# Latent attention in fp32: four query tiles per batch, probabilities and values in high and low parts, summed 512 columns at a time

### What does this kernel compute?

```python
def blocked_attention(q, k, v):
    ...
    def one(qblk):
        s = jnp.einsum('bhqd,bhkd->bhqk', qblk, k).astype(jnp.float32) * scale
        p = jax.nn.softmax(s, axis=-1)
        return jnp.einsum('bhqk,bhkd->bhqd', p.astype(v.dtype), v)
```

### Which lines change?

A batch is now four query tiles. The loop goes in slots of one key tile: in a slot TensorE turns one key tile of the four query tiles (four blocks into one bank of 512 columns), runs at most one place, some pieces of the scores of coming tiles, and the sums of the previous slot's key tile. ScalarE copies the turned bank to fp32r (`pTh`), VectorE writes what is left of it (`pTl`); the values are kept as `vh` and `vl` in the same manner. Three fp32r products of 512 columns a key tile, with the value block as the stationary operand or weights, stand where one plain fp32 product of 128 columns per query tile and key tile stood. The scaling to sum 1 moves from VectorE to ScalarE, and the output is stored by batches of four tiles. Eight probability buffers replace two.

```diff
-                    if m >= 0:
-                        pe.wait_ge(copied_v, m + 1)
-                        pe.wait_ge(copied_a, 2 * m + 2)
-                        for k in range(KEYT):
-                            last = nc.tensor.matmul(g.psum[:, 7, 0:P], v[m // XT % 2][:, k, :], pT[:, cols(k)],
-                                                    start=(k == 0), stop=(k == KEYT - 1))
...
+                def sums(tile):
+                    n, k = divmod(tile, KEYT)
+                    s, b = n // 2 % 2, tile % 2
+                    pe.wait_ge(pl_set, tile + 1)
+                    if k == 0 and n:
+                        pe.wait_ge(o_set, n)
+                    for i, (w, p) in enumerate(((vh, pTh), (vl, pTh), (vh, pTl))):
+                        last = nc.tensor.matmul(g.psum[:, 7, :], w[s][:, k, :], p[b][:, :],
+                                                start=(k == 0 and i == 0), stop=(k == KEYT - 1 and i == 2))
+                    last.then_inc(summed, 1)
...
+                for slot in hd.SLOTS:                       # TensorE
+                    tile = hd.tile(slot)
+                    if tile is not None:
+                        turn(tile)
+                    if slot in hd.beside:
+                        place(hd.beside[slot])
+                    for n, c in hd.pieces.get(slot, ()):
...
+                        last = score(n, c)
...
+                    tile = hd.tile(slot - 1)
+                    if tile is not None:
+                        sums(tile)
...
+                for slot in hd.SLOTS:                       # ScalarE
+                    if hd.finished(slot) is not None:
+                        out(hd.finished(slot))
+                    tile = hd.tile(slot)
+                    if tile is not None:
+                        high_p(tile)
+                    if slot in hd.maxed:
+                        exponents(hd.maxed[slot])
+                    if slot in hd.scaled:
+                        normalise(hd.scaled[slot])
+                    if slot in hd.beside:
+                        place(hd.beside[slot])
...
+                for slot in hd.SLOTS:                       # VectorE
+                    if slot in hd.maxed:
+                        highest(hd.maxed[slot])
+                    if slot in hd.scaled:
+                        inverse(hd.scaled[slot])
+                    tile = hd.tile(slot)
+                    if tile is not None:
+                        low_p(tile)
+                    if slot in hd.beside:
+                        take(hd.beside[slot])
+                        low(hd.beside[slot])
```

The new steps on ScalarE and VectorE:

```diff
+                    nc.scalar.copy(pTh[tile % 2][:, :], g.psum[:, turn_bank(tile), :]).then_inc(ph_set, 1)
...
+                    nc.scalar.activation(prob[m % 8], prob[m % 8], ACT.Copy, scale=inv[:, 0:1]).then_inc(normed, 1)
...
+                    nc.vector.tensor_tensor(pTl[tile % 2][:, :], g.psum[:, turn_bank(tile), :],
+                                            pTh[tile % 2][:, :].bitcast(F32), ALU.subtract).then_inc(pl_set, 1)
...
+                        nc.vector.tensor_tensor(vl[b][:, t, :], taken[:, turn % 3, P:2 * P], vh[b][:, t, :].bitcast(F32),
+                                                ALU.subtract)
```

More of the change, by code:

```diff
@@ L1460, in load_later @@
             for s in range(2):
-                a = g.later_rows + (2 * m + s) * D
+                a = g.later_rows + (2 * s + m) * D
                 sp.dma_start(g.ring[:, a:a + D], mod_row(io["mod_d"], s, 1, which)).then_inc(g.later_rows_in, 16)
@@ L1912 @@
     ORDER = [0, 1, 8, 2, 9, 3, 4, 5, 6, 7]
-    BESIDE = [3, 3, 2, 3, 2, 3, 2, 0]
+    AHEAD = 3
+    FOUR = 4
+    BATCHES = AH * XT // FOUR
+    SLOTS = range(-AHEAD, (BATCHES + 1) * KEYT + 1)
     def __init__(self):
@@ L1927, in __init__, with tile, finished @@
         self.tail = [self.OF_HEAD + n for n in range(self.LAG)]
[L1928 to L1934, removed]
+        self.beside, self.up, self.pieces, self.maxed, self.scaled = {}, {}, {}, {}, {}
+        for h in range(1, AH):
+            for i in range(self.OF_HEAD):
+                self.beside[2 * KEYT * (h - 1) - self.AHEAD + i] = self.OF_HEAD * h + self.LAG + i
+            if h + 1 < AH:
+                self.up[2 * KEYT * h - self.AHEAD - 1] = h + 1
+        for i in range(AH * XT // 2):
+            a, at = 2 * i, 5 * i - self.AHEAD
+            for n, pieces in enumerate(([(a, 0)], [(a, 1)], [(a, 2), (a + 1, 0)], [(a + 1, 1)], [(a + 1, 2)])):
+                self.pieces[at + n] = pieces
+            for m, done in ((a, at + 2), (a + 1, at + 4)):
+                self.maxed[done + 1], self.scaled[done + 2] = m, m
+    def tile(self, slot):
+        n = slot - KEYT
+        return n if 0 <= n < self.BATCHES * KEYT else None
+    def finished(self, slot):
+        n, k = divmod(slot - 1, KEYT)
+        return n - 2 if k == 0 and n >= 2 else None
     def turn(self, s):
@@ L1948, in latent_attention @@
     hd = Heads()
-    units = AH * XT
     down_w = QL + KVL + ROPE
     w_in_n = KD * down_w
-    groups = ((0, 4), (4, 8), (8, 10))
     chunks = ((0, 512), (512, 1024), (1024, TOK))
@@ L1967, in latent_attention @@
         assert sets[0] + v_at + TOK <= rows_at
-        v = [g.ring[:, a + v_at:a + v_at + TOK].rearrange("p (k n) -> p k n", k=KEYT) for a in sets]
+        vh = [ringed(f"vh{s}", [P, KEYT, P], a + v_at) for s, a in enumerate(sets)]
+        low_at = [rows_at + 4 * D - TOK, sets[1] + v_at + TOK]
+        vl = [ringed(f"vl{s}", [P, KEYT, P], a) for s, a in enumerate(low_at)]
         wih, wil = (ringed(n, [P, KD, down_w], rows_at + 4 * D + m * w_in_n) for m, n in enumerate(("wih", "wil")))
@@ L1971, in latent_attention @@
         gain = g.ring[:, w_in_n:w_in_n + D]
-        arow, brow = ([g.ring[:, rows_at + (2 * m + s) * D:rows_at + (2 * m + s + 1) * D] for s in range(2)]
+        arow, brow = ([g.ring[:, rows_at + (2 * s + m) * D:rows_at + (2 * s + m + 1) * D] for s in range(2)]
                       for m in range(2))
@@ L1981, in latent_attention @@
                    for b in range(2)] for m, n in enumerate(("hh", "hl")))
-        prob = [arena[:, b * TOK:(b + 1) * TOK] for b in range(2)]
-        pT = arena[:, 2 * TOK:3 * TOK]
-        oT = [arena[:, 3 * TOK + s * SEQ:3 * TOK + (s + 1) * SEQ] for s in range(2)]
+        prob = [arena[:, b * TOK:(b + 1) * TOK] for b in range(4)]
+        prob += [g.ring[:, a:a + TOK] for a in (rows_at, rows_at + TOK, low_at[1] + TOK, low_at[1] + 2 * TOK)]
+        assert rows_at + 2 * TOK <= low_at[0] and low_at[1] + 3 * TOK <= up_at
+        oT = [arena[:, 4 * TOK + s * BANK:4 * TOK + (s + 1) * BANK] for s in range(2)]
         cq = tile("cq", [P, XT, QL])
@@ L1988, in latent_attention @@
         cs = tile("cs", [P, NT, 2 * ROPE])
-        dump = tile("dump", [P, D])
-        lat = tile("lat", [P, QL + KVL])
-        qa_row, kva_row = tile("qa_row", [P, QL]), tile("kva_row", [P, KVL])
+        at = nc.sbuf_base
+        early = tile("early", [P, D + 2 * (QL + KVL)])
+        assert nc.sbuf_base == at + 4 * (D + 2 * (QL + KVL))
+        dump, lat = early[:, 0:D], early[:, D:D + QL + KVL]
+        qa_row, kva_row = early[:, D + QL + KVL:D + 2 * QL + KVL], early[:, D + 2 * QL + KVL:D + 2 * (QL + KVL)]
+        pTh, pTl = ([nc.alloc_sbuf_tensor_at(f"la_{n}{b}", [P, BANK], F32R, offset=at + 4 * first)
+                     for b, first in enumerate(firsts)]
+                    for n, firsts in (("pTh", (0, BANK)), ("pTl", (D, D + QL + KVL))))
         ukvh, ukvl = tile("ukvh", [P, 2, 256], F32R), tile("ukvl", [P, 2, 256], F32R)
@@ L2020, in latent_attention @@
             "scored", "max_raw", "max_set", "exp_set", "inv_set", "normed"))
-        turned, copied_a, copied_v, summed, o_set = (sem(n) for n in ("turned", "copied_a", "copied_v", "summed", "o_set"))
+        turned, ph_set, pl_set, summed, o_set = (sem(n) for n in ("turned", "ph_set", "pl_set", "summed", "o_set"))
         o_out = sem.pair("o_out")
         order = hd.ORDER
+        first_alone = max(hd.beside) + 1 - KEYT
         xs_at = [sum(1 for t in order[:p] if t < XT) for p in range(NT + 1)]
@@ L2049, in scores, with turn_bank @@
             return flat[:, 0:TOK] if n % 2 == 0 else flat[:, TOK:2 * TOK]
+        def turn_bank(n):
+            return 5 if n % 2 and n > first_alone else 6
         def prob_cols(n, k):
@@ L2070, in load_ukv, with store @@
                                  ).then_inc(ukv_in, 16)
-                def store(h):
-                    sp.wait_ge(o_set, XT * (h + 1))
+                def store(n):
+                    h, t0 = n // 2, n % 2 * hd.FOUR
+                    sp.wait_ge(o_set, n + 1)
                     settle(sp, g)
-                    dst = io["mix_d"].rearrange("(t p) c -> p t c", p=P)[:, 0:XT, h * P:(h + 1) * P]
-                    sp.dma_start(dst, oT[h % 2].rearrange("p (t n) -> p t n", n=P)).then_inc(o_out[h % 2], 16)
+                    dst = io["mix_d"].rearrange("(t p) c -> p t c", p=P)[:, t0:t0 + hd.FOUR, h * P:(h + 1) * P]
```

(171 more changed lines are left out.)

### What does the profiler show before the change?

How to read it: one execution, slowest core, us unless ns; L and a number is a source line. 1 busy time by engine, 2 the same in 40 slices (tenths; PEclk the granted TensorE clock), 3 DMA queues, 4 the chain that set the end, 5 groups by cost and what they waited for, 6 DMA issues and landing times. The chain is left out here.

```text
span 3154.3 us, 48793 instructions
## 1 busy us (share of the span) xinstructions
PE 2870.1 (91%) x17608; PEld 2341.2 (74%) x17608; DVE 2085.9 (66%) x2424; ACT 1459.1 (46%) x2151; POOL 739.5 (23%) x1243
## 2 busy tenths in 40 slices
PE   6999997789399999999978899999998939999998
PEld 3776686768277777777757788888887838888887
DVE  3576853844677677676754455555554479999997
ACT  2212113532155555555533344444443227777775
POOL 1000002800012122122125655555530001111111
PEclk8999998989699999999989999999999969999999
DMA  6367725443568788788751000000012369999995
GB/s 229 121 210 249 255 86 196 145 176 134 199 236 299 289 297 299 294 295 299 295 177 47 9 9 16 16 16 16 8 68 95 140 239 379 395 399 389 396 401 191
DMA packets 129713, 631.50 MB, mean 200 GB/s; under 512 B 14785, under 2 KB 29249, under 8 KB 70818
## 3 DMA queue, kind: packets, MB, share of 16 engines
q1 hardware_dynamic: 117282, 591.86, 49.5%
q0 software_dynamic: 12288, 37.75, 4.8%
HBM read 563.40 MB, written 66.16 MB: 200 GB/s over the span
## 5 line engine op out<-in xcount | busy, mean ns | idle before, releaser
L1823 DVE TENSOR_TENSOR ex_wlo<-ring,ex_whi 128x2048 fp32r<-128x2048 f32 x384 | 877.2, 2289 | 213.1 <-ACT ex_whi L1752 208.5
L1752 ACT CAST ex_whi<-ring 128x2048 fp32r<-128x2048 f32 x384 | 727.5, 1904 | 295.0 <-PE psum L1717 210.7
L1717 PE MATMUL psum<-ex_whi,ex_xh 128*128 128x512 f32 x1024 | 403.8, 394 | 0.0
L1717 PE MATMUL psum<-ex_whi,ex_xl 128*128 128x512 f32 x1024 | 399.4, 390 | 0.0
L1717 PE MATMUL psum<-ex_wlo,ex_xh 128*128 128x512 f32 x1024 | 398.7, 389 | 0.0
L469 PE MATMUL psum<-fr_whi,fr_hh 128*128 128x512 f32 x560 | 224.5, 403 | 11.9 <-DVE fr_hl L653 10.8
L1717 PEld LDWEIGHTS psum<-ex_whi,ex_xh 128*128 128x128 f32 x1024 | 192.2, 188 | 44.8 <-issue 6.6
L1717 PEld LDWEIGHTS psum<-ex_whi,ex_xl 128*128 128x128 f32 x1024 | 192.2, 188 | 41.0
L1717 PEld LDWEIGHTS psum<-ex_wlo,ex_xh 128*128 128x128 f32 x1024 | 192.4, 188 | 38.6
L469 PE MATMUL psum<-fr_whi,fr_hl 128*128 128x512 f32 x560 | 218.7, 393 | 0.0
L469 PE MATMUL psum<-fr_wlo,fr_hh 128*128 128x512 f32 x560 | 218.0, 391 | 0.0
(11 more groups left out here) (295 smaller groups left out, 5826.2 us busy)
## 6 DMA issues: line engine op xcount, KB each, us to landing
ring<-in_moe_w SPq DMA_DIRECT2D x384, 1024.0 KB, 8.5
fr_raw<-in_mod_w SPq DMA_DIRECT2D x40, 1024.0 KB, 5.4
rec_d<-fr_work SPq DMA_DIRECT2D x72, 256.0 KB, 5.8
fr_raw<-in_ev_w_in SPq DMA_DIRECT2D x14, 1024.0 KB, 5.7
ring<-rec_d SPq DMA_DIRECT2D x10, 1024.0 KB, 15.5
h_d<-ring SPq DMA_DIRECT2D x18, 512.0 KB, 3.0
fr_arena<-in_mod_w SPq DMA_DIRECT2D x8, 1024.0 KB, 12.0
ring<-mod_d SPq DMA_DIRECT2D x15, 512.0 KB, 7.4
```

What stands on the lines that cost most here:

```text
L1717: last = nc.tensor.matmul(g.psum[:, 2 + i % 2, :], x[:, 4 * b + k, :], w[n][:, k, :], start=(b == 0 and k == 0 and first == 0), stop=(b == ...
L1752: nc.scalar.copy(whi[m % RING][:, :, :], slot(i)[:, 4 * b:4 * b + 4, :]).then_inc(hi_set, 1)
L1823: nc.vector.tensor_tensor(wlo[n][:, :, :], slot(i)[:, 4 * b:4 * b + 4, :], whi[n][:, :, :].bitcast(F32), ALU.subtract).then_inc(lo_set, 1)
```

### What were the times without the change?

| what | value |
|---|---|
| time, median of 3 runs | 3164.01 us (3162.02 to 3170.26) |
| span of the profiled execution | 3154.3 us |
| time of that execution | not given apart from its span |
| TensorE (PE) busy, whole span | 2870.1 us (91%) |
| VectorE (DVE) busy | 2085.9 us (66%) |
| ScalarE (ACT) busy | 1459.1 us (46%) |
| GpSimd (POOL) busy | 739.5 us (23%) |
| mean granted TensorE clock | 0.960 |
| attention loop, first to last product of probabilities and values | 1826.4 to 2404.8 us |

### What happened to the run time?

New time over old: 0.9843, so faster.

The changed kernel takes 3114.34 us (median of 4 runs, 3110.99 to 3118.48) against 3163.02 us on the same chip: 48.7 us less, a ratio of 0.9843 (95% interval 0.9827 to 0.9859).

What follows compares the result with a forecast made beforehand. The prediction took TensorE to set the pace of the attention loop, busy 94.76 of 100 us. From 3164 us it took 50 for cheaper products, added 5 for the tail and 15 for waits: 3134 us, range 3110 to 3168.

Steps and rivals of the forecast that it cites:

- The plain products of a tile take 2.50 us, the new ones 1.72, so 50 us are freed: Attention loop on TensorE: fp32r products for plain fp32 ones free about 0.78 us a tile, 50 us over 64 tiles.
- Such waits cost 0.1 us a slot, 15 us, and the tail 5 us: Attention loop: waits between engines add 15 us over 160 slots; ten last slots of turns and sums alone add 5.
- ScalarE fills a slot with exponents and a place, a place must pass three engines in two slots: Attention loop: such work fills ScalarE for about a 3.4 us slot; places must pass VectorE, ScalarE and GpSimd within two.
- the forecast loads: Attention loop: ScalarE's load per query tile rises from about 4.2 to 5.8 us of 8.3.
- The forecast's other side: Attention loop: the chain through the engines sets 3.8 us slots, loop 56 us longer, kernel near 3175; slower given 0.15.

### Why was the prediction right in direction and too small?

The forecast was 3134 us, 30 us less than before; 3114.34 us was measured, 48.7 us less, within the range of 3110 to 3168. The range held, but close to its lower end and partly by luck: the sum had two wrong terms that partly cancelled, 16 us too much for the cheaper products and 36 us too much lost to waits.

**The main cause.** The attention loop, from the first product of the scores to the last product of probabilities and values, went from 604.3 to 554.4 us. TensorE was its limit before (busy 94.76 of 100 us) and after (97 to 98), and it got shorter in two ways: the products of probabilities and values fell from 148.9 to 114.8 us, and the time in which no matmul ran from 39.0 to 23.3 us. The first needs 512 columns: with the same fp32r products in pieces of 128 columns the loop took 627.0 us, longer than before. The second needs, in part, the slot (the work of one key tile for four query tiles) that lies between turning (transposing) a key tile and summing it: with the sums in the same slot as the turn the loop took 601.6 us, 47.2 us more than the change's, and the kernel 3158.16 us, 3.8 us less than before. But only 17.6 of these 47.2 us lie where there are scores to compute. 29.6 us lie in the last 13 slots, turns and sums alone, in which TensorE waited up to 1.40 us a slot and the granted clock fell to 0.50 (about half of the 29.6 us is the clock, an estimate from slots of 2.80 us before it fell and 3.90 after). Up to the last score the loop was still 39.7 us shorter than before (550.2 against 589.9 us; the change, 532.6). The fp32r pairs themselves are the smaller part: with plain fp32 products of 512 columns in the new schedule the kernel was already 35.9 of the 48.7 us faster, and of the 34.1 us that the sums lost, wider plain products alone gave 10.4.

**"The plain products of a tile take 2.50 us, the new ones 1.72, so 50 us are freed": too large.** 34.1 us were. 2.50 us is the duration of a block of 20 matmul records including the end of the last one, which overlaps with what follows; from start to next start they took 0.116 us each, 2.33 us a tile. The new products took 0.239 us rather than 0.229, 1.79 us a tile. The step set a duration against a distance of starts; both should be distances: 0.53 us a tile.

**"Such waits cost 0.1 us a slot, 15 us, and the tail 5 us": the wrong sign.** This is the step that failed most. Idle time of TensorE fell by 15.7 us in the whole loop, tail included. The tail was seen nearly rightly: from the last score to the last sum were 14.4 us before and 21.8 us after, 7.4 us more (13 slots, not ten). But the steady part had been read only for what the change adds to the other engines, not for the waits that were there and could go. The sums had waited 9.4 us for the copied probabilities of their own tile, the turns of places (a place prepares one tile of queries or keys for the next head) 28.1 us for VectorE and GpSimd; after, 3.0 and 19.6 us. That the slot's distance hides the copy and the subtraction is shown by the run that took it away: the sums then waited 35.5 us, 16.5 of them before the last score. The shorter waits of places do not come from this distance: without it their turns waited 11.1 us. Whether they wait less because places are spread more evenly (one a slot instead of up to three a tile) was not tried, and stays open.

**"ScalarE fills a slot with exponents and a place, a place must pass three engines in two slots": the danger was real, but not yet due.** ScalarE was busy 69.8 of 100 us, the share of the forecast loads, 5.8 of 8.3 us (measured: 6.0 of 8.7 us a tile). With the third product left out, 33.8 us of products went and only 10.0 us of the loop: idle rose by 19.0, mostly waits for GpSimd's part of a place. With ScalarE's square of a place ahead of its casts, which delays these by about 0.5 us, the kernel was 3130.35 us instead of 3114.34. The change sits just where TensorE's work and two chains, through GpSimd and through VectorE's low part, meet. The forecast's other side, 3.8 us a slot and 3175 us, did not come: from the first score (1812.7) to the last projection of a place (2286.1) are 135 slots, 3.51 us each.

### What carries over to other kernels?

When costing matmuls, put distances between starts against distances between starts; a block's duration adds an end that overlaps. When a schedule changes, list the waits of the limiting engine in the old profile as well and ask of each whether the new distance between producer and consumer removes it; here idle time gave 15.7 of 49.9 us. Ask also where such a distance earns its keep. Here it was worth 17.6 us while there were scores to compute and 29.6 us in the 13 slots of the tail, where without it TensorE waited in every slot and then ran at half the clock. A new order of the work is worth trying before cheaper arithmetic: with plain fp32 products of 512 columns it gave 35.6 of the 49.9 us. And once the limiting engine is 98% busy in such a pipeline, a cut of its work should be expected to arrive only in part: 10.0 of 33.8 us here.

### What did the runs show of the hardware?

Products in fp32r, weights of 128 x 128 loaded for each, from start to start at a granted clock of 1.00: 0.229 us for 512 columns in the scores, 0.118 us for 256, 0.11 us for 128. Half the columns, 128 for 256, saved almost nothing. The Trainium skill, "TensorE: Matmul & The Clock Gate", section "Back-to-back issue gap", gives 216 ns for an isolated product of 512 columns and about 81 ns (128 columns) and 131 ns (512) in a sustained stream with weight loads. The 0.229 us lie near the first figure; the two sustained ones do not hold for fp32r here, and the measured ones decide.

Plain fp32 came as two records for a product: 0.233 us in all for 128 columns and 0.86 us for 512, so plain fp32 costs 3.8 times an fp32r product of 512 columns. Over the loop three of those, 114.8 us for 160 key tiles, came to only 0.15 us a key tile less than plain fp32, 138.5 us.

TensorE's clock fell in the tail of one kernel: with turning and summing in the same slot it was busy 32.51 of the last 51.50 us of the loop, waiting up to 1.40 us in each slot, and the granted clock went from 1.00 to 0.50 (from the 2.4 to the 1.2 GHz level). The fp32r products of 512 columns then started 0.43 us apart instead of 0.23. With a slot between the two it was busy 18.47 of the last 21.80 us and kept 1.00.

A VectorE subtraction of two SBUF operands slowed beside GpSimd. Groups by line over the loop, of the change and then of the kernel with the square first, where the same subtraction falls on GpSimd's multiply of the key (L2646):

```profile
L2646 POOL TENSOR_TENSOR la_taken<-la_taken,la_gq 128x128 f32<-128x128 f32 x70 | 32.1, 458 | 0.0
L2495 DVE TENSOR_TENSOR la_vl<-la_taken,la_vh 128x128 fp32r<-128x128 f32 x70 | 21.0, 300 | 54.8 <-ACT la_kh L2345 54.8
```

```profile
L2646 POOL TENSOR_TENSOR la_taken<-la_taken,la_gq 128x128 f32<-128x128 f32 x70 | 33.2, 474 | 0.1
L2495 DVE TENSOR_TENSOR la_vl<-la_taken,la_vh 128x128 fp32r<-128x128 f32 x70 | 32.2, 460 | 77.7 <-ACT la_kh L2352 77.7
```

The mean went from 300 to 460 ns. In the change none of the 70 subtractions met that multiply; with the square first, 55 of 70 started while it ran and took 505 ns in the mean, the other 15 took 293. The Trainium skill, "SBUF — State Buffer", section "SBUF: two separate sides", says that a VectorE instruction with two SBUF inputs and a GpSimd instruction that reads SBUF hold a shared port pair one after the other. For that multiply the trace agrees: in one place it ran from 2004.07 to 2004.53 us and the subtraction, started at 2004.18, took 0.51 us and not 0.29, and all 55 ended 0.14 to 0.15 us after the multiply did. For another GpSimd instruction that reads SBUF it does not agree in full: twelve subtractions of the change lay wholly inside a multiply by one value a row (L2652, 0.60 us) and still took 0.29 us, nine took 0.34 to 0.38.
